# Hybrid decoder trunk on eight cores: residual rows kept on chip from mix output to attention output, loads reordered and paced, sample attention in three separate items

### What does this kernel compute?

```python
def cross_attend(xn, mk, mv, w_q, w_o):
    q = (xn @ w_q).reshape(bsz, t, MEM_HEADS, MEM_HEAD_DIM)
    s = jnp.einsum('bthd,bmhd->bhtm', q, mk) * (MEM_HEAD_DIM ** -0.5)
    p = jax.nn.softmax(s, axis=-1)
    o = jnp.einsum('bhtm,bmhd->bthd', p, mv).reshape(bsz, t, D_MODEL)
    return o @ w_o

def layer(x, mk, mv, buf_a, buf_b, h0, lw):
    xn = rms_norm(x, g[0])
    hb, hc, hh, u, gc, gr = jnp.split(xn @ w_in, cuts, axis=-1)
    ya, new_a = causal_dwconv(hc * hh, buf_a, conv_a_w)
    y_conv = (hb * ya) @ w_conv_out
    uc, new_b = causal_dwconv(u, buf_b, conv_b_w)
    hseq, h_last = rg_lru(uc + conv_b_b, h0, w_gate_a, b_gate_a, w_gate_x, b_gate_x, lru_lambda)
    y_rnn = hseq @ w_rnn_out
    z = jax.nn.sigmoid(gc) * y_conv + jax.nn.sigmoid(gr) * y_rnn
    x = x + rms_norm(z @ w_mix_out, g[1])
    x = x + rms_norm(cross_attend(rms_norm(x, g[2]), mk, mv, w_q_x, w_o_x), g[3])
    gate, up = jnp.split(rms_norm(x, g[4]) @ w_ffn_in, 2, axis=-1)
    x = x + rms_norm((jax.nn.silu(gate) * up) @ w_ffn_out, g[5])
    return x, new_a, new_b, h_last
```

### What was edited?

- The eight prompt blocks of x of a pass have a home each on chip from `mo` to `ao`: four old slots, three (`xe`) over buffers that are idle then, two (`xr`) over the last part of R. `mo` no longer stores them, `ao` no longer loads them. A first pre-norm loads nine blocks at once.
- In `mo`, `sc` and `ao` matmul results go to four bank pairs in turn instead of three.
- `sa1` (scores) and its softmax (now `sv`) are separate items, with other work between them and `sa2`; they sit elsewhere in the list, none in `mo` or `sc`. The scan is an item of its own after them.
- FFN's first three items are done by halves of 512 tokens: six groups on the first half, then six on the second (before: three and three).
- Mix output and FFN output weights are loaded one block at a time, each behind a matmul; the attention weights' load moves from the first `z` item to the third. Cached keys and values are asked for at separate items.
- At the start x is asked for ahead of the vectors, and most ring loads wait for x.

```diff
 NW = 10
-NXU = 4
+NXH = 9
+HOME = (0, 1, 4, 5, 6, 2, 3, 7, 8)
 NXT = 3
...
-class Ring:
-
-    def __init__(self, counts, name, indices):
+class Banks:
+
+    def __init__(self, counts):
         self.counts = counts
-        self.name = name
-        self.indices = indices
-        self.k = 0
-        self.ends = {i: [] for i in indices}
-
-    def take(self, q, key, ends):
-        i = self.indices[self.k % len(self.indices)]
-        self.k += 1
-        for event in self.ends[i]:
-            q.wait_ge(*event)
-        self.ends[i] = ends
-        self.counts.slots[(self.name,) + key] = i
+        self.ends = {b: [] for b in range(8)}
+        self.pairs = 3
+        self.k = {"pair": 0, "one": 0}
+
+    def take(self, q, name, key, ends):
+        k = self.k[name]
+        self.k[name] += 1
+        i = k % self.pairs if name == "pair" else 6 + k % 2
+        for b in ((2 * i, 2 * i + 1) if name == "pair" else (i,)):
+            for event in self.ends[b]:
+                q.wait_ge(*event)
+            self.ends[b] = ends
+        self.counts.slots[(name,) + key] = i
         return i
...
+        self.xr = nc.alloc_sbuf_tensor_at("sb_xr", [128, 2, D], F32, offset=nc.sbuf_base - 32768).ap()
...
+        self.xe = at("xe", 49152, [128, 3, D], F32)
...
+            if kind in ("mo", "ao"):
+                h = HOME[b]
+            elif kind == "pre" and p == 0:
+                h = b
+            else:
+                h = self.xring % 4
+                self.xring += 1
+            self.home[key] = h
+            if kind != "ao" or b == SBLK:
+                self.xuse.append(key)
+                self.xprev[key] = self.held.get(h)
+            self.held[h] = key
             self.tuse.append(key)
             add(kind, l, p, b, blocks)
...
+                    elif c % 2 == 1:
+                        add("sv", l, 1, 9 + c // 2)
                     else:
-                        if c % 2 == 1:
-                            add("sa1", l, 1, 6 + c // 2)
-                        elif c > 0:
-                            add("sa2", l, 1, 6 + c // 2 - 1)
+                        if c > 0:
+                            add("sa2", l, 1, 9 + c // 2 - 1)
+                        add("sa1", l, 1, 9 + c // 2)
+                    if c > 0:
+                        add("scan", l, p, c - 1)
                 add("tail", l, p)
-                if p == 0:
-                    self.add_kv2(add, l, 7)
-                else:
-                    add("sa2", l, 1, 9)
                 for c in range(NCH):
                     add("z", l, p, c, [(n, c) for n in ("gc", "gr", "yc", "yr")])
-                    if p == 1:
-                        add("sa1" if c % 2 == 0 else "sa2", l, 1, 10 + c // 2)
+                    if p == 0 and c == 0:
+                        self.add_kv2(add, l, 7)
+                    if p == 1 and c in (0, 2, 4, 6):
+                        add("sa2", l, 1, 12 + c // 2)
+                    if p == 1 and c in (1, 3, 5):
+                        add("sa1", l, 1, 13 + c // 2)
+                        add("sv", l, 1, 13 + c // 2)
                 gain(7 * l + 1, "mo1", l, p)
...
-                add("ff", l, p, 0, [("fg", 0), ("fu", 0), ("fg", 1)])
-                add("ff", l, p, 1, [("fu", 1)])
-                for j in range(2, NJ):
+                add("ffh", l, p, 0, [(n, j) for j in range(NHF) for n in ("fg", "fu")])
+                for j in range(NHF, NJ):
                     add("ff", l, p, j, [("fg", j), ("fu", j)])
-                    if l == 0 and p == 0 and 2 <= j < 18 and j % 2 == 0:
-                        norm("pre", 0, 1, (j - 2) // 2)
-                        if j == 16:
+                    if l == 0 and p == 0 and 4 <= j < 20 and j % 2 == 0:
+                        norm("pre", 0, 1, (j - 4) // 2)
+                        if j == 18:
                             add("pre_end", 0, 1)
-                    if p == 0 and j in (2, 7, 12, 17):
-                        add("sa1", l, 1, (j - 2) // 5)
-                    if p == 0 and j in (5, 10, 15, 20):
-                        add("sa2", l, 1, (j - 5) // 5)
+                    if p == 0 and j in (6, 10, 14, 18, 21):
+                        add("sa2", l, 1, (j - 5) // 4)
+                    if p == 0 and j in (3, 7, 11, 15, 19):
+                        add("sa1", l, 1, (j - 3) // 4)
+                        add("sv", l, 1, (j - 3) // 4)
                 gain(7 * l + 5, "fo1", l, p)
...
-        return self.xi[key] % NXU
+        return self.home[key]
 
     def xslot(self, key):
-        return self.x[:, self.xi[key] % NXU, :]
+        h = self.home[key]
+        if h < 4:
+            return self.x[:, h, :]
+        return self.xe[:, h - 4, :] if h < 7 else self.xr[:, h - 7, :]
+
+    def wait_x_in(self, q, key):
+        kind, l, p, b = key
+        if kind == "ao" and b < SBLK:
+            q.wait_ge("dve_did", "x", "mo", l, p, b)
+        else:
+            q.wait_ge("x_in%d" % self.home[key], key)
...
+            self.banks.pairs = 4 if kind in ("mo", "sc", "ao") else 3
...
+    def pe_ff_half(self, l, p, j):
+        pe = self.pe
+        for hf, part in ((0, "a"), (1, "b")):
+            self.wait_xnT(pe, "ff", l, p, part)
+            src = lambda k: self.xnT[:, k, hf * 512:(hf + 1) * 512]
+            for c in range(NHF):
+                b = self.banks.take(pe, "pair", ("ffh", l, p, c, hf), [("dve_did", "hh", l, p, c, hf)])
+                for i, n in enumerate(("fg", "fu")):
+                    q = j + 2 * c + i
+                    dst = self.ps[:, b * 1024 + i * 512:b * 1024 + i * 512 + 512]
+                    self.pe_done(self.pe_group(q, [(dst, src)])[0], n + "h", l, p, c, hf)
+                    if hf == 1 and p == 0:
+                        self.weights_over(q)
...
+    def sg_half(self, c, hf):
+        n = (hf * NHF + c) % 4
+        return self.sg[n // 2][:, (n % 2) * 512:(n % 2) * 512 + 512]
+
+    def act_ff_half(self, l, p):
+        act = self.act
+        a = act.eng
+        act.wait_ge("dve_did", "z", l, p, NCH - 1)
+        if p == 0:
+            act.wait_ge("dve_did", "zss", l, NCH - 1)
+        for hf in range(2):
+            for c in range(NHF):
+                n = hf * NHF + c
+                if n < 4 and n % 2 == 0:
+                    act.wait_ge("x_out%d" % HOME[2 + n // 2], ("ao", l, p, 2 + n // 2))
+                    act.wait_ge("dve_did", "xn", "ao", l, p, 2 + n // 2)
+                act.wait_ge("pe_did", "fgh", l, p, c, hf)
+                if n > 3:
+                    act.wait_ge("dve_did", "hh", l, p, (n - 4) % NHF, (n - 4) // NHF)
+                self.act_do(a.activation(out=self.sg_half(c, hf), in_=self.pair("ffh", l, p, c, hf)[:, 0:512], func=AF.Silu),
+                            "sgh", l, p, c, hf)
...
+        if j == 8:
+            dve.wait_ge("x_out7", ("ao", l, p, 7))
+            if p == 1:
+                dve.wait_ge("x_out8", ("ao", l, p, SBLK))
...
+                self.pool_ring(3)
+                pool.wait_ge("x_in7", ("pre", 0, 0, 7))
                 self.pool_ring(5)
                 self.pool_bd(0)
                 self.pool_ring(NW)
...
-            elif kind == "z" and c == 0:
-                pool.wait_ge("dve_did", "hs", l, p, 7)
-                if p == 0:
-                    pool.wait_ge("dve_did", "hss", l, 7)
-                for q in range(2):
-                    b = WB_OF["mo"] + 4 * q
-                    e.dma_start(out=self.wmo[:, 4 * q:4 * q + 4, :],
-                                in_=self.d["wb"][l, b:b + 4].rearrange("b p n -> p b n")).then_inc(
-                        *self.C.up("mo_in", by=16))
+            elif kind == "z":
+                if c == 0:
+                    pool.wait_ge("dve_did", "hs", l, p, 7)
+                    if p == 0:
+                        pool.wait_ge("dve_did", "hss", l, 7)
+                else:
+                    pool.wait_ge("pe_did", "yr", l, p, c - 1)
+                e.dma_start(out=self.wmo[:, c, :], in_=self.d["wb"][l, WB_OF["mo"] + c]).then_inc(*self.C.up("mo_in", by=16))
                 self.C.mark("mo_in", l, p)
-            elif kind == "ao" and c < 4:
-                self.pool_fo(l, p, c)
+            elif kind == "sc" and c % 2 == 1:
+                pool.wait_ge("pe_did", "m", "sc", l, p, c - 1)
+                self.pool_fo(l, p, c // 2)
+            elif kind == "ao" and c in (0, 2, 4):
+                pool.wait_ge("pe_did", "m", "ao", l, p, c)
+                self.pool_fo(l, p, 4 + c // 2)
...
-            elif kind == "ff" and c < 7:
+                self.pool_ck(l, 0)
+                self.pool_cv(l, 0)
+            elif kind == "ff" and c < 18:
+                if c > NHF:
+                    pool.wait_ge("pe_did", "fu", l, p, c - 1)
                 self.pool_fo(l, p, 4 + c)
-            elif kind == "sa2":
-                if c < NSEQ_S - 1:
-                    self.pool_cache(l, c + 1)
+            elif kind == "sv" and c < NSEQ_S - 1:
+                self.pool_ck(l, c + 1)
```

(106 more changed lines are left out.)

191 lines of the change are left out of this document (96 added, 95 removed).

### What did one profiled run look like?

How to read it: one execution, slowest core, us unless ns; L and a number is a source line. 1 busy time by engine, 2 the same in 40 slices (tenths; PEclk the granted TensorE clock), 3 DMA queues, 4 the chain that set the end, 5 groups by cost and what they waited for, 6 DMA issues and landing times.

```text
span 2938.0 us, 38011 instructions; the slowest of 8 cores (2899.1 to 2938.0 us)
## 1 busy us (share of the span) xinstructions
PE 2491.2 (85%) x13336; PEld 1176.8 (40%) x13336; DVE 1287.1 (44%) x1524; ACT 1116.5 (38%) x1807; POOL 473.7 (16%) x972
## 2 busy tenths in 40 slices
PE   2998967799886897599989899669998778778998
PEld 1554523344332343255444444224443334333554
DVE  3784256222575245411358723542225642453112
ACT  3783134342475134211257812432225631342111
POOL 1432100110122110011013411002102221101100
PEclk9999989899998998799999999879999989888999
DMA  9779588999544988974557685999764478978512
GB/s 215 130 136 177 81 198 177 191 178 172 134 77 105 158 154 175 199 114 68 138 141 136 132 168 94 199 202 139 107 159 88 70 150 135 188 173 176 79 33 94
DMA packets 310395, 414.22 MB, mean 141 GB/s; under 512 B 170688, under 2 KB 179008, under 8 KB 309184
## 3 DMA queue, kind: packets, MB, share of 16 engines
q0 software_dynamic: 101728, 204.51, 45.2%
q1 hardware_dynamic: 208480, 207.28, 27.1%
HBM read 504.72 MB, written 73.19 MB: 197 GB/s over the span
## 4 chain that ended last, share of the span: by engine, by line
PE 54%; DMA 16%; ACT 10%; DVE 9%; issue 8%; SPq 1%; POOL 0%; DVEq 0%; ACTq 0%; POOLq 0%
PE ps L422 39%; PE ps L545 14%; DMA sb_xnT<-sb_xt 8%; DMA q_ckT<-ck 3%; DMA sb_wring<-wb 2%; DVE ps L1070 2%; DVE sb_xt L1087 1%; ACT sb_xt L762 1%; ACT t_uc L816 1%; DVE t_G L1119 1%; DVE t_ya L1096 1%; DVE t_hs L1171 1%; SPq L1600 1%; ACT L906 1%; ACT t_a L880 1%
## 5 line engine op out<-in xcount | busy, mean ns | idle before, releaser
L422 PE MATMUL ps<-sb_xnT,sb_wring 128*128 128x512 bf16 (+1 forms) x7488 | 1432.4, 353 | 194.4 <-DMA sb_xnT<-sb_xt 74.3
L422 PEld LDWEIGHTS ps<-sb_xnT,sb_wring 128*128 128x128 bf16 x7488 | 674.0, 99 | 936.3 <-issue 285.5
L1354 POOL DMA_DIRECT2D sb_wring<-wb x528 | 281.0, 538 | 1364.7 <-PE ps L422 1084.5
L1245 DVE TENSOR_TENSOR sb_R<-ps,t_sg 128x1024 bf16<-128x1024 f32 x88 | 107.7, 1224 | 516.5 <-PE ps L422 487.4
L545 PE MATMUL ps<-t_wfo,sb_R 128*128 128x512 bf16 x1408 | 305.9, 379 | 0.0
L762 ACT ACTIVATE sb_xt<-ps 128x1024 bf16<-128x1024 f32 x102 | 104.3, 1023 | 513.5 <-PE ps L545 276.3
L955 ACT ACTIVATE t_sg<-ps 128x1024 f32<-128x1024 f32 x88 | 90.1, 1024 | 412.2 <-PE ps L422 412.0
L422 PE MATMUL ps<-sb_R,sb_wring 128*128 128x512 bf16 x1024 | 233.6, 384 | 9.1 <-DMA sb_wring<-wb 9.1
L545 PE MATMUL ps<-t_wqk,sb_xnT 128*128 128x512 bf16 x512 | 136.3, 433 | 88.8 <-DVE sb_stat L1083 74.2
L545 PEld LDWEIGHTS ps<-t_wfo,sb_R 128*128 128x128 bf16 x1408 | 137.1, 98 | 165.1 <-issue 0.8
L1066 DVE RECIPROCAL sb_stat<-sb_stat 128x1 f32<-128x1 f32 x102 | 16.5, 162 | 403.9 <-ACT sb_stat L766 403.8
(11 more groups left out here) (128 smaller groups left out, 2084.5 us busy)
## 6 DMA issues: line engine op xcount, KB each, us to landing
sb_wring<-wb POOLq DMA_DIRECT2D x528, 256.0 KB, 6.5
xd<-sb_x SPq DMA_DIRECT2D x85, 512.0 KB, 4.6
sb_x<-xd SPq DMA_DIRECT2D x85, 512.0 KB, 5.3
t_wfo<-wb POOLq DMA_DIRECT2D x44, 512.0 KB, 10.7
sb_x<-xp SPq DMA_DIRECT2D x32, 512.0 KB, 5.7
q_ckT<-ck POOLq DMA_DIRECT2D x32, 512.0 KB, 8.8
q_cvs<-cv POOLq DMA_DIRECT2D x32, 512.0 KB, 11.5
sb_gain<-gains SPq DMA_DIRECT2D x26, 512.0 KB, 7.1
```

Of the source, the lines that this page charges most:

```text
L422: last.append(pe.eng.matmul(dst, w[:, k, :], src(k), start=(k == 0), stop=(k == NCH - 1)))
L1245: self.dve_do(v.tensor_tensor(out=self.R[:, j, :], in0=self.pair("fu", l, p, j), in1=self.sg[j % 2], op=ALU.mult), "h", l, p, j)
L1354: pool.eng.dma_start(out=self.wblk(j), in_=self.d["wb"][l, WB_OF[name] + i]).then_inc(*self.C.up("w_in%d" % (j % NW), j, by=16))
```

### What were the times without the change?

| | |
|---|---|
| time, median of 3 | 2939.34 us (2939.3 to 3035.43) |
| profiled execution | 2939.55 us, span of the slowest core 2938.0 us, of all cores 2899.1 to 2938.0 us |
| granted TensorE clock, mean by core | 0.933 to 0.941 |
| TensorE matmul busy | 2491.2 us (85%) |
| VectorE / ScalarE / GpSimd busy | 1287.1 us (44%) / 1116.5 us (38%) / 473.7 us (16%) |
| HBM read / written | 504.72 MB / 73.19 MB, 197 GB/s |
| chain that ended last | PE 54%, DMA 16%, ACT 10%, DVE 9%, issue 8% |

### Faster or slower?

Change in run time: -4.8%.

The changed kernel takes 0.952 of the time before, with a 95% interval of 0.9476 to 0.9563: about 2799 us against 2939 us, 140 us less. The profiled execution took 2800.03 us, its slowest core spanned 2798.5 us, all cores 2773.3 to 2798.5 us. Their granted clock was 0.958 to 0.962, where it had been 0.933 to 0.941.

What follows compares the result with a forecast made beforehand. It took TensorE as the bound nearly everywhere except the token-major stages, where the DMA engines were 0.92 and 0.91 busy. Sum: 2939 - 140 (token-major) - 8 (start) - 20 (z) = 2771 us; predicted 2775 us, 2705 to 2855 us.

Steps and rivals of the forecast that it cites:

- Token-major stages, predicted 140 us by 43 us of x traffic a stage: Mix output to attention output, four stages: x no longer stored and reloaded, about 130 us instead of 163 to 168.
- paced weights "one block": Token-major stages: pacing the FFN weights takes one block more out of the stage's traffic.
- 58 to 59 us a stage that it counted as lost: Token-major stages: TensorE works only 110.1 of 168 and 103.8 of 163 us; granted clock is part of the loss.
- The fourth bank pair, said to be what lets TensorE use the room: Token-major stages: with FFN's six half groups it lets TensorE use the freed time; counted within the 140 us.
- Recurrent stages, predicted at nothing: Recurrent stages: their chain is not touched, so no gain was counted.
- a danger of 2 us a chunk: Scan's later place on VectorE might add 2 us to each of 32 chunks; part of the slower case.
- z stage, predicted 20 us: Opening of the z stage, DMA engines full: paced loads give 5 us in each of four passes.
- Start, predicted 8 us: Kernel start, TensorE working 8.1 of 60 us: asking for x first shortens it by 8 us.
- The strongest way to the other side: Seven x loads ahead of transposes and late FFN weights return nearly all 43 us a stage, scan adds 2 a chunk: 2960 us.

### Why was the prediction right in its sum and wrong in its parts?

The prediction said 2775 us, 2705 to 2855 us, and faster by over 2% with 0.91. The time is about 2799 us, 0.952 of before. The likeliest value was 24 us too low (its terms gave 2771 us), and the parts were off by more, in both directions; that they cancelled was luck.

**What the measured gain is made of.** No single cause carries it. The stage sums, added over the passes that they stand for, come to -141.7 us: -101.0 from mix output to attention output, -14.8 from there to the FFN output, -41.2 and -7.9 in the recurrent stages of second and first half passes, -36.9 in z, +60.1 in the FFN output of first half passes. With one part undone at a time, the whole time grew by 49 us (34 to 63) for the order of scan and softmax on VectorE, 26 us for the paced mix-output and attention weights, 19 us for the paced FFN output weights, 15 us for x kept on chip and 4 us for the fourth bank pair (not told from nothing). The 26 and 19 us are ratios to runs of the kernel before that took 2951 to 2972 us instead of 2939; by the times themselves they are 48 and 41 us. So these runs don't rank the first three; x kept on chip, which the prediction put first, is worth less than a third of the first. What the three in the middle have in common is that fewer bulk transfers stand beside those that TensorE is waiting for.

**Token-major stages, predicted 140 us by 43 us of x traffic a stage.** This was the step that failed in its size and its reason. The stages gave 101 us to the last attention-output matmul and 116 us with the FFN stretch. With every prompt block of x stored and read back as before, only 28 us of that came back, and 15 us of the time. The mistake was to count bytes: 8.4 MB at the stage's mean of 197 GB/s was taken as time on the path, as if the DMA engines at 0.91 busy were the bound. What held TensorE was when the transposes got through. FFN output weights loaded in bursts, with x kept on chip, cost 44.6 us there, more than all x traffic did: in the first pass a transpose issued beside such a burst landed after 21.4 us instead of 3.0 to 3.7, ScalarE waited 20.3 us for it to free the buffer it had to write, and TensorE stood 19.6 us for the norm behind ScalarE. The kernel before shows the same chain with 21.3 and 20.5 us; in the changed kernel TensorE's wait at that place is 1.3 us. The prediction had given paced weights "one block". Part of the 58 to 59 us a stage that it counted as lost lay beyond the stage, too, as its windows ran on into FFN: up to the last attention-output matmul TensorE idled 34 and 42 us in the first two passes, and idles 12 and 26 us now. The three causes add up (x traffic, bursts and three pairs together cost 74 us against 82 for the sum of the three alone), and 42 us of the 116 are left. 18 of them, in second half passes, go with the sample attention that left these stages, and about 25 lie where FFN now starts by halves; both are argued from the stage sums of that run, not shown alone.

**The fourth bank pair, said to be what lets TensorE use the room.** Without it TensorE finished the attention outputs of the four passes 45 us later, and the FFN stretches were 36 us shorter. It moves a wait from one place to another; the time changed by 4 us. In the first pass TensorE stood 18.8 us at FFN's first item with the pair; without it, it stood 11.8 us within the attention output instead.

**Recurrent stages, predicted at nothing.** Wrong, and the largest gain that was missed, 49 us of stage time. The prediction took the chain there as untouched, since no product or activation in it changed. But VectorE's queue had: the scan, 2.35 us and its product of 1.22 us, stood ahead of the row maximum of the sample softmax; ScalarE waited 5.69 us for that maximum before it could empty the bank that TensorE needed, and TensorE stood 6.70 us, of which 3.57 are left. With the scan put back ahead alone, the kernel took 0.9687 of the time before instead of 0.952, and these stages took 39 us more. The prediction even named the later scan as a danger of 2 us a chunk. The profile before had the sign of it: 50.2 us of TensorE waiting for ScalarE in 12 waits, the longest 6.7 us. A second piece, seen in the traces and not run alone, was a wait of 11.4 us for a sample transpose in each of the two second-half stages, which is gone as the product now comes two items behind the scores.

The table load that stands in that chain took 1.28 us before and after. The Trainium skill, "ScalarE: Activation LUTs", section "What ACT_TABLE_LOAD costs", gives about 1283 ns for it, and the trace agrees; the change did not lessen these loads (143 a core, where there were 132), only the idle time ahead of this one.

**z stage, predicted 20 us.** Right in mechanism, short in size: 36.9 us; in second-half passes the wait that went was for cached keys, loaded behind the weights (14.6 us). With the mix-output and attention weights loaded in one burst again it gave back 41.7 us of stage time (262.7 and 235.5 instead of 240.3 and 216.2) and 26 to 48 us of the whole.

**Start, predicted 8 us.** Wrong: TensorE stood 63.2 us for the first transpose, where it had stood 46.7, and the first pass's recurrent stage ended where it had (247.5 us, before 248.3). Two transposes took from 14.63 to 36.8 us on SyncE's queue behind nine loads of x of 512 KB that had all been asked for at once: x came first, and with it the queue that its own transposes had to stand in.

**What the prediction did not see: the FFN output of first half passes, 60 us longer.** 155.9 us became 216.0. The loads of x for that stage are now asked for behind eight transposes that take 34.1 us to issue, where they had been loaded ahead; and four sample sequences are worked off between its blocks instead of two, each with a transpose on the same queue and a product on TensorE's. TensorE stood up to 25.2 us for one of them, 33.8 and 19.5 us in the two passes for such transposes, where it had stood at most 3. Spreading the eight transposes over four blocks gave 21 us of the time back (0.9447 of before) and left 34 us over the stage before, mostly waits of the same kind; that these come from four sequences instead of two is argued, not run. The 60 us lost here, the 24 us too many in the token-major and FFN stages and the 8 at the start happened to be near the 49 us missed in the recurrent stages and the 17 in z, so the sum came out by luck.

The strongest way to the other side, as the prediction put it, was seven x loads ahead of the transposes on one queue. At the start that happened: x loads ahead of the transposes, and the first matmul 16 us later. In the FFN output it was the other way round, eight transposes ahead of the x loads, as a part of the 60 us; the token-major stages, where it had been expected, took 101 us less. The sum of that way was wrong as well: 43 us in each of four stages and 64 us for the scan, on 2771 us, give 3007 us and not 2960. The scan's later place, the other part of that danger, turned out to be a gain of 49 us.

The Trainium skill, "DMA: Bandwidth & Descriptors", section "Issuing engines are not separate DMA queues", says that transfers started by SyncE and by GpSimd end on the same 16 DMA engines and interleave. The traces agree in that with weights issued by GpSimd in a burst a SyncE transpose beside it landed after 21.4 us, and without the burst after 3.0 to 3.7 us.

Open stays how the 42 us left in the token-major and FFN stretches divide between the halves and the place of the sample attention. The place of the sample attention in the z stage, and the cached keys asked for earlier, were not run alone either. And the first-half FFN output is known to some 10 us only: in six more kernels with the same code there it was 203 to 209 us, against 216 in the changed kernel's own profile, so that stage lost 48 to 60 us.

### What carries over to other kernels?

In an in-order queue the cheapest gain is to put the short operation that another engine waits for ahead of the long one that nobody waits for yet: moving a 2.35 us scan behind a softmax was worth 49 us here, leaving out 32 stores and 32 loads of 512 KB a core 15 us. Don't turn bytes saved into time where the DMA engines are busy but TensorE waits for a small transfer; ask which transfer ends its wait and what was issued ahead of that one, on every queue. And when loads are made later to keep a queue free, look at what now stands ahead of them: here eight transposes, at 21 of the 60 us lost in that stage.

### What did the runs show of the hardware?

A DMA transpose held SyncE's queue for 1.2 us in most cases: on core 4 under 1.35 us in 114 of 170 before and in 125 of 170 after, but over 4 us in 14 of them in both, up to 20.5 us before and 15.1 us after. Around the FFN output of the first pass eight in a row held it for 34.07 us after (core 4), from 1.24 to 12.42 us each, and for 20.85 us before (core 1); the share of the DMA engines was 1.14 and 1.17 meanwhile, so that share doesn't tell the two apart. The instruction holds back everything behind it in the queue, not only itself.

From issue to landing such a transpose took 3.0 to 3.7 us in the first pass of the changed kernel between 386 and 413 us, and 17.9 to 23.1 us beside a burst of eight blocks of weights and two of cached keys and values, in the kernel before and in the run with the bursts alone.

The granted clock was higher where TensorE had fewer gaps: in one pair of recurrent chunks the gaps shrank by 3.1 us, the clock went from 0.92 to 0.95, and the pair from 40.8 to 37.4 us.
